# Order of the high-weight and low-weight matmuls in split-fp32 projections: pairs of tiles against one tile at a time

## The edit

H and L of a tile now follow each other. Before, an even tile issued only its H, and the odd tile behind it issued its own H, its own L, and then the L of the even tile. So the order of four matmuls goes from H(k-1), H(k), L(k), L(k-1) to H(k-1), L(k-1), H(k), L(k). Operands, number of matmuls, number of weight loads, waits and releases stay as they were. The branch that is changed is that of all split weights with 128-channel units; `vs`, `vw` and `uv` have another.

```diff
@@ -972,12 +972,10 @@
                                     else:
                                         t = mm(out[:, 0:SEQ], ring[:, w], moving(u, k0 + k)[0], start, stop)
                                     continue
+                                xh, xl = moving(u, k0 + k)
                                 wh = high[:, g + k * nc_:g + k * nc_ + 128]
                                 mm(shaped(out[:, :], 2, SEQ), wh, halves(u, k0 + k), start, False)
-
-                                for j in (k, k - 1) if k % 2 else ():
-                                    w = slice(at + j * nc_, at + j * nc_ + 128)
-                                    t = mm(out[:, 0:SEQ], ringl[:, w], moving(u, k0 + j)[0], False, stop and j == k - 1)
+                                t = mm(out[:, 0:SEQ], ringl[:, w], xh, False, stop)
                         if off + 128 >= nc_ or u.kind in ("vs", "vw", "uv"):
                             t.then_inc(used.sem, used.inc(m))
```

## The computation

```python
# first_block
h = rms_norm(x, norm1_w[l])
proj = h @ w_in[l]
# ... nsa_mixer -> o_nsa, gated_deltanet -> o_dn, gates from proj
mixed = g_nsa * (o_nsa @ w_up_nsa[l]) + g_dn * (o_dn @ w_up_dn[l])
x = x + mixed @ w_o[l]
h2 = rms_norm(x, norm2_w[l])
x = x + (jax.nn.silu(h2 @ w_ffn_gate[l]) * (h2 @ w_ffn_up[l])) @ w_ffn_down[l]
# second_block
h = rms_norm_2(x, attn_norm_g[l])
proj = h @ w_in[l]
# ... rwkv7_mixer -> y_rwkv, mla_mixer -> y_mla
x = x + y @ w_out[l]
h = rms_norm_2(x, ffn_norm_g[l])
x = x + conv_glu_ffn(h, ffn_w_gate[l], ffn_w_up[l], ffn_conv_w[l], ffn_conv_b[l], ffn_w_down[l])
return rms_norm_2(x, final_norm_g)
```

## Where the time went without the edit

| quantity | value |
|---|---|
| time, median of 3 runs | 2997.34 us (2997.16 to 2999.05) |
| profiled execution: its own time, its span | 2997.34 us, 2995.5 us |
| TensorE matmul busy | 2904.0 us, 97% |
| TensorE weight load busy | 2543.8 us, 85% |
| VectorE busy | 2062.6 us, 69% |
| ScalarE busy | 1366.1 us, 46% |
| mean granted TensorE clock | 0.979 of full speed |
| DMA | 476.13 MB, mean 159 GB/s |

### One profiled run, no edit

The page is one execution under the profiler, slowest core; times in us unless marked ns, Lnnn a source line. Parts: engine busy times, 40 slices in busy tenths (PEclk is TensorE's granted clock), DMA queues, the critical chain, the costliest instruction groups (busy, mean ns, idle before and its releaser), DMA issues.

```text
span 2995.5 us, 42748 instructions
## 1 busy us (share of the span) xinstructions
PE 2904.0 (97%) x16976; PEld 2543.8 (85%) x16976; DVE 2062.6 (69%) x3119; ACT 1366.1 (46%) x2050; POOL 366.7 (12%) x404
## 2 busy tenths in 40 slices
PE   7999999999999999999998999999799999999997
PEld 6888888888888888888887899888688888888886
DVE  6785787766776666656668977866477777657655
ACT  5452354455554445444445433422255444434434
POOL 2120011110111111001002111100011111101102
PEclk9998999999999999999999999999799999999998
DMA  5353333455555555555555422311155555555554
GB/s 207 134 167 109 119 127 120 141 169 187 189 187 189 190 190 188 191 190 189 190 179 191 148 92 80 114 55 57 50 176 185 189 189 190 190 190 190 190 178 153
DMA packets 132246, 476.13 MB, mean 159 GB/s; under 512 B 14672, under 2 KB 14928, under 8 KB 131792
## 3 DMA queue, kind: packets, MB, share of 16 engines
q1 hardware_dynamic: 132048, 473.40, 47.4%
HBM read 471.24 MB, written 2.10 MB: 158 GB/s over the span
## 4 chain that ended last, share of the span: by engine, by line
PE 92%; DVE 4%; ACT 2%; issue 1%; DMA 0%; POOL 0%; DVEq 0%; ACTq 0%; SPq 0%; POOLq 0%
PE ps L855 92%; DVE ringl L1837 1%; PE ps L858 1%; DVE U L1837 1%; ACT high L1379 1%; DVE U L1846 0%; DVE hr L1846 0%; ACT U L1379 0%; DVE xT L1837 0%; DMA ring<-in_w_dram 0%; POOL U L2519 0%; DVE hx L1837 0%; DMA xT<-in_x_dram 0%; ACT U L1390 0%; DVE yur L1837 0%
## 5 line engine op out<-in xcount | busy, mean ns | idle before, releaser
L855 PE MATMUL ps<-hr,high 128*128 128x512 f32 x4688 | 1516.6, 402 | 26.1 <-DVE ringl L1837 19.0
L1837 DVE TENSOR_TENSOR ringl<-ring,high 128x1024 fp32r<-128x1024 f32 x882 | 1078.6, 1224 | 449.5 <-ACT high L1379 449.2
L1379 ACT ACTIVATE high<-ring 128x1024 fp32r<-128x1024 f32 x882 | 916.5, 1041 | 672.0 <-PE ps L855 658.8
L855 PEld LDWEIGHTS ps<-hr,ringl 128*128 128x128 f32 x4688 | 884.3, 189 | 207.4 <-issue 2.0
L855 PE MATMUL ps<-hr,ringl 128*128 128x256 f32 x4688 | 924.8, 279 | 0.0
L855 PEld LDWEIGHTS ps<-hr,high 128*128 128x128 f32 x4688 | 725.5, 190 | 33.3 <-issue 23.6
L855 PE MATMUL ps<-yur,high 128*128 128x512 f32 x2176 | 684.9, 396 | 13.4 <-DVE yur L1837 7.1
L2519 POOL TENSOR_TENSOR U<-U,rs 128x256 f32<-128x256 f32 x293 | 272.3, 929 | 1897.0 <-DVE U L1837 1866.0
L1379 ACT ACTIVATE U<-ps 128x256 f32<-128x256 f32 (+3 forms) x494 | 180.5, 376 | 708.8 <-PE ps L855 648.0
L855 PEld LDWEIGHTS ps<-yur,ringl 128*128 128x128 f32 x2176 | 412.1, 189 | 92.6
L855 PE MATMUL ps<-yur,ringl 128*128 128x256 f32 x2176 | 432.6, 280 | 0.0
(11 more groups left out here) (161 smaller groups left out, 1188.8 us busy)
## 6 DMA issues: line engine op xcount, KB each, us to landing
ring<-in_w_dram SPq DMA_DIRECT2D x872, 512.0 KB, 3.3
ring<-in_w_dram SPq DMA_DIRECT2D x32, 256.0 KB, 3.3
xT<-in_x_dram SPq DMA_DIRECT2D x4, 512.0 KB, 7.4
out_dram<-hx SPq DMA_DIRECT2D x4, 512.0 KB, 3.0
cst<-in_cst_dram SPq DMA_DIRECT2D x1, 1754.5 KB, 14.1
yT<-in_lora_dram SPq DMA_DIRECT2D x1, 1024.0 KB, 7.2
U<-in_lora_dram SPq DMA_DIRECT2D x1, 512.0 KB, 4.4
posi<-in_pos_dram SPq DMA_DIRECT2D x1, 128.0 KB, 3.4
```

Source lines behind the costliest of these rows:

```text
L855: return e.matmul(out, l, r, start=start, stop=stop)
L1379: return e.activation(out, i, ACT.Copy, scale=scale)
L1837: return e.tensor_tensor(out, a, b, op)
```

## A guess before measuring

The prediction took TensorE's stream of split tiles to bound the kernel. It added 6864 x 3.4 ns = 23 us to 2997 us, giving 3020 us, with a range of 2975 to 3070 and a chance of 0.47 for slower.

## On the chip

The edit cost 0.8% of the run time.

The kernel with the change takes 3019.93 us (median, 3018.28 to 3023.47) against 2998.12 us (2997.16 to 2999.05): a ratio of 1.008 with a 95% interval of 1.0067 to 1.0093, some 22 us slower. The profiled execution spans 3018.3 us where it was 2995.5.

A forecast was written before the change was run, and what follows sets the result against it.

The forecast's parts named there:

- What bounds the stage: Where the change acts, TensorE bounds the kernel with 92% of the chain of waits; waits, loads and DMA stay.
- The rule behind the direction: In split tiles, a matmul's slot goes with what precedes it: a tile costs 0.36 instead of 0.35 us.
- The rival reading: In split tiles, slot lengths go with what follows: 0.34 us a tile, 34 us earlier, 2963 us; chance of faster 0.24.
- The third: In split tiles, a matmul costs only its columns: nothing changes, 2997 us; chance of the same 0.29.
- The term of the sum: All 6864 split tiles take 3.4 ns more each, a third of the 0.01 us step: 23 us.
- The reason given: Each short L must hide the next tile's high-weight load just after a long matmul, without a second of its length; 23 us.

## Looking back

### Why the time was right and the reason was not

Below, H is the long matmul of a 128 x 128 weight tile (high weights, 512 columns) and L the short one (low weights, 256 columns). A slot is the time from a matmul's start to the next one's.

**The main cause.** In the two feed-forward layers TensorE has nothing to do but these tiles, for some 740 us each, and there the strict alternation H L H L settles into a period of 353.3 ns a tile, where the order H H L L had 348.3 ns (gate and up tiles) and 345.0 ns (down tiles). The two layers grew by 11.1 and 12.4 us; everything else together changed by -0.7 us. With the old order put back in these two layers alone, and the new one kept everywhere else, the kernel took 2998.94 us, the time before; with the new order in these layers alone it took 3018.23 us.

**What bounds the stage: right.** The prediction put the end time on TensorE's stream, with no wait added or removed. After the change the idle time in front of H is the same (25.6 us for 26.1 in the larger group), and the full clock is granted in these stretches in both kernels.

**The rule behind the direction: wrong.** The prediction said that the length of a matmul's slot goes with the matmul ahead of it, H behind L 0.24 and H behind H 0.23 us, L behind H 0.12 and L behind L 0.11 us. It read these from starts rounded to 0.01 us, two of them from weight loads in place of matmuls. The start records of the kernel before, averaged over a gate stretch, give 232.9 ns for H behind L and 233.4 behind H, 114.6 for L behind H and 115.8 behind L: no such rule. In down tiles H behind L is even the shorter, 227.2 ns against 230.8 behind H. By the rule with these numbers the new order would have come out 0.8 ns a tile faster in gate and up, and about 1 ns in down. The slots of the old order don't tell those of the new one; all became longer once the order changed, 236.6 ns for H and 116.7 for L in that stage. The rival reading, that the slot goes with what follows, fails in the same way: it gives 349.2 ns a tile in that stage (233.4 + 115.8). Its 2963 us, with a chance of 0.24 for faster, also lay outside the range of 2975 to 3070. The third, that only columns count, fails too: the same 768 columns took 345 to 353 ns.

**The term of the sum: right in total only.** It was 3.4 ns on each of 6864 tiles, 23 us. Measured, it was 5.0 ns on 2816 tiles of gate and up and 8.3 ns on 1408 tiles of down, 14.1 + 11.7 = 25.8 us by the periods and 23.5 by the stretches. Most of that difference lies in the first layer's last eight blocks of down tiles: there short waits for `ringl` held the old order at 360 to 390 ns a tile, and most of these tiles now take 353. On the remaining 2640 tiles the net was about nothing. The match of 3020 and 3019.93 us rests on that coincidence.

**The reason given: half borne out.** It was that a short L must hide the load of the next weights, with no second matmul of the same length to settle in. That a short L is needed is shown: with L widened to 512 columns the alternating and the paired order took 961.51 us each in the first feed-forward layer, and not a nanosecond of the step was left. Whether L must be short or only of another length than H, no run tells apart. That longer runs settle better is wrong: with four H and then four L the kernel took 3011.38 us, slower than with pairs. That the weight load is what the short L collides with was argued and not shown: no run changed a load, and in either order one load of 128 columns starts with each L. The records of loads are 0.19 us long in both orders, but they overlap their neighbours, so no run here shows the load's own length. The Trainium skill, in "TensorE: Matmul & The Clock Gate", section "LDWEIGHTS (loading the stationary operand)", puts a load at its columns over 1.2 GHz, an estimate of 106.7 ns for 128 columns, which is as long as the 256 columns of L at 2.4 GHz.

**What else it was not.** With L one tile late, so that it never reads what the H ahead of it has read, the kernel took 3019.54 us. With L added into the other half of the PSUM bank it took 3018.89 us. With the pair mirrored to H L L H, the old sequence of lengths over other neighbours, it took 2997.99 us, and each place in gate tiles kept its length to 0.1 ns. So the moving data that two neighbours share, the PSUM columns that L writes and the tiles that meet do not make the step; what is left is the sequence of long and short. It does not fix the period alone: in pairs gate and up tiles had 348.3 ns and down tiles 345.0 with the same sequence, and no run says why.

**What stays open.** The alternating order has a second rhythm of 346.7 ns a tile, less than the 348.3 of pairs. In down tiles the faster rhythm had 348.8 ns, more than the 345.0 of pairs. The kernel with the change runs in the faster one in parts of other stages. This is the timeline of PE after at 165 us:

```profile
164.70 0.39 PE L855 MATMUL ps<-hr,high 128*128 128x512 f32 x1
164.93 0.27 PE L855 MATMUL ps<-hr,ringl 128*128 128x256 f32 x1
165.04 0.40 PE L855 MATMUL ps<-hr,high 128*128 128x512 f32 x1
165.27 0.28 PE L855 MATMUL ps<-hr,ringl 128*128 128x256 f32 x1
165.39 0.39 PE L855 MATMUL ps<-hr,high 128*128 128x512 f32 x1
...
166.09 0.39 PE L855 MATMUL ps<-hr,high 128*128 128x512 f32 x1
```

Four tiles take 166.09 - 164.70 = 1.39 us, against 1.42 at 1000 us in the same run, with operands from buffers of the same names. By the start records the tiles at 165 us go 350, 343, 350, 343 ns, and at 1000 us 349, 350, 361, 349, 350, 361: the slow rhythm repeats every three tiles. Outside the feed-forward layers tiles of both kinds occur: where they follow each other without a wait (under 362 ns a tile) they averaged 348.3 ns before and 349.8 after, some 3 us over about 2030 tiles. Shorter waits gave that back, as with the waits included the runs of split tiles there took 867.7 us before and 868.0 after. In the feed-forward layers the rhythm changed only where one lot ended and the next began. When only the feed-forward layers alternated, the last lot of gate and up tiles in the first layer ran at 346.7 ns and the lots ahead of it at 353.3; in the kernel with the change, with the same code in that layer, that lot too ran at 353.3. So it is not the work of the layer alone that decides. Nor is it drawn anew at each beginning: with the first two tiles of each unit of 128 channels in pair order, 346 of 348 blocks of eight gate and up tiles still missed the fast rhythm, and the kernel took 3019.47 us. What selects it was not found.

### What to carry to other kernels

Where TensorE is never idle, 1% hides in the distance between starts: count the matmuls in a long window, or average the starts, stage by stage, before and after; TensorE's busy share was 97% in both kernels and does not show it. Do not price a new order by the slots of the old one, above all not from two-digit starts; time it in the longest undisturbed stretch, as the step stood there and not in the stages with waits. When long and short matmuls alternate, each with its own weights, try them grouped in twos, and do not expect that longer groups are better.

### What the runs showed of the hardware

At the full clock each matmul with its own weight load took more than its columns. With L widened, streams of matmuls of 512 columns alone had 226.7 ns a matmul in gate and up tiles, 13.3 ns above the 213.3 of their columns at 2.4 GHz. There H and L in pairs had 14.2 ns above their columns on average ((348.3 - 320) / 2), alternating ones 13.3 or 16.7 in the two rhythms. The Trainium skill, in "TensorE: Matmul & The Clock Gate", section "Back-to-back issue gap", gives columns over 2.4 GHz plus 2.5 ns for a matmul by itself, an estimate of 215.8 ns for 512 columns, and says that in a stream of loads and matmuls both set the spacing. The 226.7 ns lie 11 ns above the first; the second is not shown here, as no run changed a load.

At the lower level of the clock, 1.2 GHz, the surplus and the step are both gone. This is the timeline of PE at the start, before and then after, each with its window from 23 to 26.8 us. Ahead of these matmuls TensorE had waited for `ringl` for 6.52 and 6.58 us:

```profile
25.01 1.06 PE L855 MATMUL ps<-hr,high 128*128 128x512 f32 x2
25.86 0.63 PE L855 MATMUL ps<-hr,ringl 128*128 128x256 f32 x2
26.29 1.05 PE L855 MATMUL ps<-hr,high 128*128 128x512 f32 x2
```

```profile
23.00:26.80 3.80, 3.24 (x10) 2.77 (x11) 3.80 (x4) 0.54 (x1) 0.00 (x0) 0.50 0.01 2
```

```profile
24.75 0.63 PE L855 MATMUL ps<-hr,high 128*128 128x512 f32 x1
25.17 0.41 PE L855 MATMUL ps<-hr,ringl 128*128 128x256 f32 x1
25.39 0.63 PE L855 MATMUL ps<-hr,high 128*128 128x512 f32 x1
```

```profile
23.00:26.80 3.80, 3.50 (x11) 3.02 (x12) 3.65 (x4) 0.28 (x1) 0.00 (x0) 0.51 0.00 1
```

With 0.50 and 0.51 of the clock granted, two tiles in pairs take 26.29 - 25.01 = 1.28 us and one alternating tile 25.39 - 24.75 = 0.64 us: the 768 columns at 1.2 GHz and nothing more, in either order.
